# Four groups of 96 rows laid into three of 128 in the scatter of a mixture of experts

## What was changed

In `scatter` three products a tile take the place of four. The groups were (high, expert 0), (high, expert 1), (low, expert 0), (low, expert 1), 96 rows each. Now (high, 0), (low, 0) and (low, 1) stand in rows 0 to 95 of three operands, and the high part of expert 1 is copied in three pieces of 32 rows to their rows 96 to 127, in `y_lo(1)`. `oht` gets a third column block, and its rows 96 to 127 hold the matching pieces of expert 1's matrix, written in `slot_values`. In `y_hi` ScalarE's first activation now waits for the products themselves; only the second one waits for VectorE's moved rows (`yt`).

```diff
@@ -213,7 +213,7 @@
         wr = at("wr", 24576, [128, KT, 32])
         xg = at("xg", 24576, [128, KT, 2 * CAP])
         oh = at("oh", 40960, [128, 3, 2 * CAP], f32r)
-        oht = at("oht", 44032, [128, 2, T], f32r)
+        oht = at("oht", 44032, [128, 1, 3, T], f32r)
         sgm = at("sgm", 30720, [128, GRP, UPW])
         hm = at("hm", 48960, [128, FE])
         hx = [at(f"hx{e}", 63040 + 4224 * e, [128, FET, CAP]) for e in range(2)]
...
@@ -318,7 +318,7 @@
 
         def y_part(buf, e, q):
 
-            return buf[0:CAP, 4 * e + q, 0:DQ]
+            return buf[:, 4 * e + q, 0:DQ]
 
         def moe_slot(j):
 
...
@@ -953,11 +953,12 @@
 
                     def y_hi(e):
 
-                        act.wait_ge(y_t, it * 2 + (e + 1))
+                        act.wait_ge(moe_used, it * PAIR_CHUNKS + (4 * e + 20))
                         b = y_banks(e)[0]
                         act.activation(a_hi[0:CAP, 4 * e:4 * e + 3, 0:DNQ],
                                        ps[0:CAP, b:b + 2, :].rearrange("p b (q c) -> p (b q) c", c=DNQ)[:, 0:3],
-                                       ACT.Copy, scale=slot_v[0:CAP, e:e + 1]).then_inc(y_h, 1)
+                                       ACT.Copy, scale=slot_vs[0:CAP, e:e + 1]).then_inc(y_h, 1)
+                        act.wait_ge(y_t, it * 2 + (e + 1))
                         act.activation(a_hi[0:CAP, 4 * e + 3, 0:DNQ], yt[0:CAP], ACT.Copy).then_inc(y_h, 1)
 
                     gate(0)
...
@@ -1485,27 +1486,31 @@
                 for p in range(4):
                     it = r * 4 + p
 
-                    def slot_values():
-
-                        dve.wait_ge(oht_mm, it + 1)
+
+                    def slot_values(n, pair):
+
+                        slot_v, strip_v, turned_in = slot_vs[:], strip_vs[:], oht[:, 0]
+                        dve.wait_ge(oht_mm, n + 1)
                         for u in range(2):
                             got = ps[0:CAP, 6 + u, 0:3 * SEL].rearrange("p (i c) -> p i c", c=SEL)
-                            pair = got[:, :, 128:128 + 2 * E].rearrange("p i (h c) -> p i h c", c=E)
-                            dve.tensor_reduce(slot_v[0:CAP, u:u + 1], pair[:, :, :, 2 * p + u:2 * p + u + 1], AX.XYZ,
-                                              ALU.add)
-                            ins = dve.tensor_reduce(slot_v[0:CAP, 2 + u:3 + u], got[:, :, 128 + 2 * E:SEL], AX.XY,
-                                                    ALU.add)
+                            both = got[:, :, 128:128 + 2 * E].rearrange("p i (h c) -> p i h c", c=E)
+                            dve.tensor_reduce(slot_v[0:CAP, u:u + 1], both[:, :, :, 2 * pair + u:2 * pair + u + 1], AX.XYZ, ALU.add)
+                            ins = dve.tensor_reduce(slot_v[0:CAP, 2 + u:3 + u], got[:, :, 128 + 2 * E:130 + 2 * E], AX.XY, ALU.add)
                         ins.then_inc(gs_sum, 1)
-                        dve.wait_ge(gs_sum, it + 1)
+                        dve.wait_ge(gs_sum, n + 1)
                         dve.tensor_copy(strip_v[0:CAP], slot_v[0:CAP].unsqueeze(1).to_broadcast([CAP, GRP, 4]))
                         for a in range(GRP):
                             ins = dve.tensor_copy(strip_v[96:128, a], slot_v[32 * a:32 * a + 32])
                         ins.then_inc(gs_cp, 1)
-                        for u in range(2):
+                        for j, u in enumerate((0, 0, 1)):
                             got = ps[0:CAP, 6 + u, 0:3 * SEL].rearrange("p (i c) -> p i c", c=SEL)
-                            dve.tensor_copy(oht[0:CAP, u, 0:SEQ].rearrange("p (i c) -> p i c", c=128),
-                                            got[:, 0:2, 0:128])
-                            dve.tensor_copy(oht[0:CAP, u, SEQ:T], got[:, 2, 0:DEC]).then_inc(oht_cp, 1)
+                            dve.tensor_copy(turned_in[0:CAP, j, 0:SEQ].rearrange("p (i c) -> p i c", c=128), got[:, 0:2, 0:128])
+                            dve.tensor_copy(turned_in[0:CAP, j, SEQ:T], got[:, 2, 0:DEC])
+                        for j in range(3):
+                            got = ps[32 * j:32 * j + 32, 6 + 1, 0:3 * SEL].rearrange("p (i c) -> p i c", c=SEL)
+                            dve.tensor_copy(turned_in[96:128, j, 0:SEQ].rearrange("p (i c) -> p i c", c=128), got[:, 0:2, 0:128])
+                            ins = dve.tensor_copy(turned_in[96:128, j, SEQ:T], got[:, 2, 0:DEC])
+                        ins.then_inc(oht_cp, 2)
 
                     def hidden(e):
 
...
@@ -1550,8 +1555,12 @@
                             scalar=slot_v[0:CAP, e:e + 1], in1=a_hi[0:CAP, 4 * e:4 * e + 3, 0:DNQ].bitcast(f32),
                             op0=ALU.mult, op1=ALU.subtract).then_inc(y_l, 1)
                         dve.wait_ge(y_h, it * 4 + (2 * e + 2))
-                        dve.tensor_tensor(a_lo[0:CAP, 4 * e + 3, 0:DNQ], yt[0:CAP],
-                                          a_hi[0:CAP, 4 * e + 3, 0:DNQ].bitcast(f32), ALU.subtract).then_inc(y_l, 1)
+                        ins = dve.tensor_tensor(a_lo[0:CAP, 4 * e + 3, 0:DNQ], yt[0:CAP],
+                                                a_hi[0:CAP, 4 * e + 3, 0:DNQ].bitcast(f32), ALU.subtract)
+                        if e:
+                            for a, dst in enumerate((a_hi[96:128, 0:4], a_lo[96:128, 0:4], a_lo[96:128, 4:8])):
+                                ins = dve.tensor_copy(dst[:, :, 0:DNQ], a_hi[32 * a:32 * a + 32, 4:8, 0:DNQ])
+                        ins.then_inc(y_l, 1)
 
                     def scattered(it):
 
...
@@ -2030,24 +2040,24 @@
                                                     hm[0:CAP, f * 128:f * 128 + 128], ident[0:CAP, 0:CAP])
                             last.then_inc(hx_mm, 1)
 
-                    def scatter(it):
-
+                    def scatter(it, p):
+
+                        turned_in = oht[:, 0]
                         pe.wait_ge(ga_cp, it * 4 + 7)
                         pe.wait_ge(y_l, it * 4 + 4)
                         for f in range(KT):
                             if f >= 4:
                                 pe.wait_ge(scat_add, it * 8 + (f + 5))
                             w = slice((f % 2) * 128, (f % 2) * 128 + 128)
-                            for e in range(2):
-                                for part, y in enumerate((a_hi, a_lo)):
-                                    last = pe.matmul(ps[:, scatter_bank(f), 0:T], y_part(y, e, f // 2)[:, w],
-                                                     oht[0:CAP, e], start=e == 0 and part == 0, stop=e == 1 and part == 1)
+                            for j, (y, e) in enumerate(((a_hi, 0), (a_lo, 0), (a_lo, 1))):
+                                last = pe.matmul(ps[:, scatter_bank(f), 0:T], y_part(y, e, f // 2)[:, w],
+                                                 turned_in[:, j], start=j == 0, stop=j == 2)
                             last.then_inc(scat_mm, 1)
 
                     for u in range(PAIR_CHUNKS):
                         moe_chunk(u)
                         if u == 1 and p:
-                            scatter(r * 4 + (p - 1))
+                            scatter(r * 4 + (p - 1), p - 1)
                         if u == (2 if p else 0):
                             slots()
                         if u == 9:
```

More of the change, by code:

```diff
@@ L241, in build @@
         rsk = at("rsk", 80896, [128, 3])
-        slot_v = at("slot_v", 80928, [128, 4])
-        strip_v = at("strip_v", 80960, [128, GRP, 4])
+        slot_vs = at("slot_v", 80928, [128, 4])
+        strip_vs = at("strip_v", 80960, [128, GRP, 4])
         iot = at("iot", 79488, [128, 128])
@@ L944, in gate @@
                             act.activation(sgm[:, a], ps[:, a, 0:UPW], ACT.Silu,
-                                           scale=strip_v[:, a, 2 + e:3 + e]).then_inc(m_silu, 1)
+                                           scale=strip_vs[:, a, 2 + e:3 + e]).then_inc(m_silu, 1)
                     def hidden_out(e):
@@ L1564, in _ @@
                         scattered(r * 4 + (p - 1))
-                    slot_values()
+                    slot_v, strip_v = slot_vs[:], strip_vs[:]
+                    slot_values(it, p)
                     one_hots(it + 1)
@@ L2057, in _ @@
                     gather(it + 1)
-                scatter(r * 4 + 3)
+                scatter(r * 4 + 3, 3)
             pe.wait_ge(n_rt, order["fin"])
```

## The program it belongs to

```
for each of two layers:
    x += mixer(rms_norm(x)); x += cross_attention(rms_norm(x))
    x += swiglu(rms_norm(x))                # layer 0
    x += moe_swiglu(rms_norm(x))            # layer 1, the change acts here
y = rms_norm(x)

def moe_swiglu(h, ...):                     # 8 experts, top 2, 264 tokens, width 1024, hidden 1408
    combine = top-2 softmax gates, 264 x 8
    for e in range(8):
        out += combine[:, e] * ((silu(h @ w_gate[e]) * (h @ w_up[e])) @ w_down[e])
```

## Baseline

| | |
| --- | --- |
| time, median of 3 runs | 1048.81 us (1048.37 to 1049.17) |
| profiled execution: its own time, its span | 1048.41 us, 1046.6 us |
| TensorE busy | 1029.9 us (98% of the span) |
| VectorE busy | 534.8 us (51%) |
| ScalarE busy | 385.1 us (37%) |
| idle before the expert products (L2017 PE) | 0.0 us |
| share of the chain that ended last: TensorE | 93% |
| of it the expert products L2017, the scatter L2043 | 33%, 2% |
| DMA engines busy in the last 16 of 40 slices, tenths | 7 9 9 9 7 9 9 9 7 9 9 9 8 9 9 6 |
| granted TensorE clock | nine tenths or more in all 40 slices |

### Its profile

The page is one execution under the profiler, slowest core; times in us unless marked ns, Lnnn a source line. Parts: engine busy times, 40 slices in busy tenths (PEclk is TensorE's granted clock), DMA queues, the critical chain, the costliest instruction groups (busy, mean ns, idle before and its releaser), DMA issues.

```text
span 1046.6 us, 25184 instructions
## 1 busy us (share of the span) xinstructions
PE 1029.9 (98%) x10957; PEld 824.5 (79%) x10957; DVE 534.8 (51%) x898; ACT 385.1 (37%) x578; POOL 91.6 (9%) x102
## 2 busy tenths in 40 slices
PE   7999999999999999999999999999999999999996
PEld 6999998799999999999999687446645654565455
DVE  5999774587666655678966563111311221112124
ACT  6786462375555534458643254000100100010003
POOL 5113020020000001110221021000000000000000
PEclk9999999999999999999999999999999999999999
DMA  9446779655455643454569967999799979998996
GB/s 357 153 159 218 255 279 385 273 202 188 173 187 189 241 178 130 134 200 161 206 243 398 391 212 299 372 391 379 298 373 389 379 277 397 373 354 311 389 378 246
DMA packets 35984, 290.95 MB, mean 278 GB/s; under 512 B 4064, under 2 KB 4320, under 8 KB 7088
## 3 DMA queue, kind: packets, MB, share of 16 engines
q1 hardware_dynamic: 34928, 284.54, 72.3%
q0 software_dynamic: 960, 4.97, 1.3%
HBM read 284.00 MB, written 5.50 MB: 277 GB/s over the span
## 4 chain that ended last, share of the span: by engine, by line
PE 93%; DVE 2%; ACT 2%; issue 1%; POOL 1%; DMA 1%; SPq 0%; DVEq 0%; ACTq 0%
PE ps L2017 33%; PE ps L1588 16%; PE ps L1589 16%; PE ps L1590 16%; PE ps L1959 2%; PE ps L2043 2%; PE ps L1834 1%; PE ps L1868 1%; PE ps L1854 1%; PE ps L1808 1%; PE ps L2029 1%; ACT whi L610 1%; PE ps L1733 1%; DMA raw<-dense_in_dram 1%; DVE wlo L996 1%
## 5 line engine op out<-in xcount | busy, mean ns | idle before, releaser
L996 DVE TENSOR_TENSOR wlo<-raw,whi 128x1024 fp32r<-128x1024 f32 (+1 forms) x180 | 238.2, 1341 | 84.6 <-ACT whi L610 78.7
L1588 PE MATMUL ps<-a_hi,whi 128*128 128x264 f32 x928 | 265.9, 287 | 4.2 <-DVE a_lo L1036 3.0
L1589 PE MATMUL ps<-a_lo,whi 128*128 128x264 f32 x928 | 263.0, 283 | 0.0
L1590 PE MATMUL ps<-a_hi,wlo 128*128 128x264 f32 x928 | 262.9, 283 | 0.0
L610 ACT ACTIVATE whi<-raw 128x1024 fp32r<-128x1024 f32 (+1 forms) x179 | 191.6, 1083 | 134.2 <-PE ps L1590 124.5
L1588 PEld LDWEIGHTS ps<-a_hi,whi 128*128 128x128 f32 x928 | 174.8, 188 | 6.4 <-DVE a_lo L1036 2.4
L1589 PEld LDWEIGHTS ps<-a_lo,whi 128*128 128x128 f32 x928 | 174.8, 188 | 0.3
L1590 PEld LDWEIGHTS ps<-a_hi,wlo 128*128 128x128 f32 x928 | 174.0, 188 | 0.0
L2017 PE MATMUL ps<-raw,xg 128*32 128x352 f32 x1536 | 117.4, 460 | 0.0
L2017 PE MATMUL ps<-wide,xg 128*32 128x352 f32 x1536 | 115.1, 459 | 0.0
L2017 PEld LDWEIGHTS ps<-wide,xg 128*32 128x32 f32 x1536 | 49.9, 110 | 63.7 <-issue 63.7
(11 more groups left out here) (298 smaller groups left out, 1572.3 us busy)
## 6 DMA issues: line engine op xcount, KB each, us to landing
raw<-dense_in_dram SPq DMA_DIRECT2D x59, 1024.0 KB, 4.9
raw<-moe_in_dram SPq DMA_DIRECT2D x36, 1408.0 KB, 7.4
wide<-moe_in_dram SPq DMA_DIRECT2D x36, 1408.0 KB, 8.5
raw<-gu_in_dram SPq DMA_DIRECT2D x22, 1024.0 KB, 4.9
raw<-moe_in_dram SPq DMA_DIRECT2D x12, 1536.0 KB, 8.7
wide<-moe_in_dram SPq DMA_DIRECT2D x12, 1536.0 KB, 9.5
raw<-cache_in_dram SPq DMA_DIRECT2D x12, 1024.0 KB, 8.5
wcache<-cache_in_dram SPq DMA_DIRECT2D x12, 1024.0 KB, 7.0
```

Source lines behind the costliest of these rows:

```text
L996: dve.tensor_tensor(wlo[m % 4][:, 0:w], raw[:, k % RAWS, c:c + w], whi[m % 4][:, 0:w].bitcast(f32), ALU.subtract).then_inc(lo_done, 1)
L1588: pe.matmul(out, w_hi, m_hi_, start=first, stop=False)
L1589: pe.matmul(out, w_hi, m_lo_, start=False, stop=False)
L1590: return pe.matmul(out, w_lo, m_hi_, start=False, stop=last)
```

## On the chip

About level: a run takes 0.34% less time than it did.

The changed kernel takes 1044.46 us, median of 7 runs (1043.62 to 1045.99); the kernel before, in 7 runs, 1048.09 us (1046.76 to 1049.17). The ratio is 0.9966, with a 95% interval of 0.9955 to 0.9977: 3.6 us faster, between 2.4 and 4.7 us. The profiled execution after took 1045.07 us with a span of 1043.3 us; before, 1048.41 us and 1046.6 us. So the spans differ by 3.3 us.

A forecast was written before the change was run, and what follows sets the result against it. TensorE was taken to bound the four expert pairs. 2.9 us from three scatters, with +0.8 or -0.7 us at the last, gave -2.1 or -3.6 us; taking -3.2 us, it forecast 1045.6 us, between 1044.6 and 1047.2.

The forecast's parts named there:

- The three scatters inside the pairs: Scatters of the first three pairs: eight of 32 products fewer save 0.98 us each, 2.9 us in all.
- Going from 96 to 128 rows: Scatter products on TensorE: more rows should cost nothing, as a product's time goes by its 264 columns.
- VectorE's added work hidden in those pairs: First three pairs: VectorE's moves and some 2 us more for oht are hidden, as the scatter follows later weight chunks.
- The rate of the three moves of the high part: VectorE's 32x1024 moves before the last scatter: about 1.1 us each at one element a cycle, 0.6 us at double rate.
- single-rate case: Moves at one element a cycle: y ready at 1032.6 us, last scatter 1.8 us later, -2.1 us in all.
- The last pair, where the scatter is exposed: Fourth scatter: starts 1.8 or 0.3 us later, regains 0.98 us; the end moves by +0.8 or -0.7 us.
- ScalarE's early start: Last pair: ScalarE starts beside the yt moves, so VectorE's two subtractions end near 1029.3 us, 1.0 us earlier.
- VectorE's eight adds, 3.86 us, pace the results of the last scatter: Last scatter: the adds pace its results, but TensorE's 3.58 us of sums of squares hide that.
- The way to a slower kernel: Busy DMA engines set the pairs' pace, 2.9 us lost; 1.34 us moves delay last scatter 2.5 us: about 1050.3 us; slower 0.03.

## Looking back

### Why the prediction was right in its mechanism and missed its range

It forecast 1045.6 us with a range of 1044.6 to 1047.2 us, from a kernel before of 1048.81 us. Measured were 1044.46 us, 0.14 us below the range, beside 1048.09 us for the kernel before: a gain of 3.6 us where 3.2 us were forecast. The step that failed, as far as the runs show, is the starting time of the sum: 1048.81 us, the median of three runs, was taken without any spread of its own, and these three with four more gave 1048.09 us. That is 0.7 us of the 1.1 us by which the forecast was too high; the other 0.4 us is the larger gain, within the noise of the comparison. The one term of the gain that was mis-sized, the last pair, erred the other way and explains nothing of it. The main cause of the gain is what it said: each scatter issues 24 products in place of 32, on the engine that bounds this stage. With one product of each three issued twice, everything else as changed, the kernel took 1048.71 us, the same as the kernel before (ratio 1.0003, 0.9993 to 1.0012).

- **The three scatters inside the pairs, forecast at 3 x 0.98 = 2.9 us: right.** They fell from 4.11 us to 3.13 and 3.12 us each, and the distance between scatters by 0.99 us. Going from 96 to 128 rows cost nothing: 32 products of 128 rows took 4.11 us, like 32 of 96 rows. Of the weight load that goes with each product the Trainium skill says in "TensorE: Matmul & The Clock Gate", section "Part 2: What happens when you issue a matmul", that its timing goes by columns and the row count does not matter. The trace agrees: a weight load of 128 columns took 0.188 us with 96 rows and with 128.
- **VectorE's added work hidden in those pairs: right.** Its busy time rose by 13.2 us over the kernel, and with four products a tile again, and all of this work kept, the scatters stood 97.50 us apart, as before the change.
- **The rate of the three moves of the high part, held "a little likelier" to be double: right, and undervalued.** A move of 32x1024 took 0.69 us, while a two-input operation of that width in the same kernel took 1.31 us (the 1.34 us of the forecast is a mean over 1024 and 1408 elements). The comparison with that operation gave the forecast a single-rate case (-2.1 us in all) that never applied, and the figure was taken between the two. The Trainium skill has the distinction in "VectorE: DVE Perf Modes", section "The perf-mode tier table (the rule you actually need)": a copy of 4-byte values within SBUF runs at twice the base rate, `tensor_tensor` on such values at the base rate, and any operand in PSUM takes that gain from the copy. The trace agrees on all three: 0.69 us for 1024 elements here, 1.31 us with two inputs, and 0.42 us for only 256 elements read from PSUM. A copy of 8 elements from PSUM took 0.15 us, so the 248 elements more took 0.27 us, about 1.1 ns each by this estimate, while the move took under 0.7 ns an element.
- **The last pair, where the scatter is exposed, forecast at -0.7 us at double rate: the mis-sized term of the gain; it was -0.2 us.** From the start of the last gather to the end of the last scatter it took 4.65 + 3.93 = 8.58 us before and 5.18 + 3.19 = 8.37 us after. By the starts of the products, the scatter started 0.7 us later, not 0.3 us: the moves took 2.09 us and not 1.8 us, and 0.14 us lay between the last move and the first product, for which the sum had no term. It then regained 0.90 us, not 0.98 us, as 24 products after the stop took 3.04 us and without the stop 2.96 us. With the moves taken out (and that part of y left out of the sum) the gap vanished. That ScalarE's early start saves about 1 us there was right: put back to its old wait, the last scatter came 0.94 us later. In the kernel before, by itself, the same early start changed nothing (1048.46 us beside 1048.60 us), as no scatter waited for y there. The forecast of 3.2 us left about 0.3 us of gain for this pair, since it stood between both rates; that this is near the 0.2 us measured is luck, too little belief in the double rate against too short a wait.
- **That VectorE's eight adds, 3.86 us, pace the results of the last scatter: wrong, without effect.** The 3.86 us were TensorE's pace, four products an add. With three they took 3.01 us, and 3.85 us again with four.
- **The way to a slower kernel, weights that set the pairs' pace: it did not happen.** The distance between scatters followed the products to 0.01 us, and no wait for weights appears on TensorE behind 640 us, though the DMA engines were 93% busy from the first scatter to the last.
- **The starting time and the range: this is what put the result outside, too tight on the low side.** The low edge stood 1.0 us under the forecast, while the kernel before itself ran from 1046.87 to 1050.18 us in 25 later runs; the three runs that the forecast started from spanned 0.8 us, and their median of 1048.81 us stood 0.7 us above that of the seven. Over the 25 runs the median was 1048.60 us, so how much of the miss is the starting time and how much the seven runs of the changed kernel stays open. The range held the spread of the sum and not that of the base. Of the 3.6 us measured the traces account for 3.15 us in the changed stage and 3.3 us in the span; the rest lies within the interval of 2.4 to 4.7 us, and no cause is claimed for it.

### What to carry to other kernels

Where TensorE never waits and operands fill fewer than 128 rows, packing them to 128 takes off whole products, worth their distance in the stream (0.123 us here); the rearranging costs nothing where the engine that does it has slack, and must be counted only at the last, exposed use. Before an engine's stretch is called a pace, ask whether it was following another: the adds' 3.86 us were four products each. Removing a wait that has slack is worth nothing alone (here a ratio of times of 1.0003) and 0.94 us once added work has used up that slack, so such a pair of edits is to be costed together.

### What the runs showed of the hardware

- TensorE stopped for half a microsecond before the last scatter, and the chain then shows 24 products in 3.19 us against 2.96 us in an unbroken stream; with 32 products it was 4.15 against 3.93 us. Most of this is how the pieces are cut: in the unbroken stream a product starts before the one ahead of it ends, and the chain counts it from that end. By starts, from the first product to the first operation behind the scatter, it was 3.04 against 2.96 us, and 3.99 against 3.94 us. So what the stop cost beyond the later start was 0.05 to 0.08 us. The first product after it lasted 0.36 us in the timeline, those behind it 0.28 to 0.29 us. The Trainium skill ("TensorE: Matmul & The Clock Gate", section "Part 2: What happens when you issue a matmul") says that in a stream one product's drain overlaps the next one's fill; the trace agrees in that products of 0.28 us start 0.12 us apart. Whether the 0.05 to 0.08 us is a fill that the stop uncovered was not isolated.
- The profile named ScalarE's copy, over at 1028.49 us, as releaser of a scatter that started at 1028.51 us, though the code does not wait for that copy. VectorE's moves had ended at 1028.37 us, and 0.14 us lay between a last move and a first product also in the kernel where ScalarE's early start was taken back (1029.22 to 1029.36 us). With the moves left out, the scatter started at 1027.84 us, before that kernel's last copy did at 1028.03 us. A releaser by time is checked against the waits in the code.
